# A two-layer hybrid encoder: GLA levels and states half a unit later, the retention's turn back a unit later, one gate tile ahead of attention, and the squares of h in the up pairs

## The chip, the core and the metric

The kernel runs on one core of a Trainium2 chip. The metric is the device time of one execution in microseconds (us). Each number shown is a median of several runs; the profile is of one execution. TensorE (PE) does the matmuls, VectorE (DVE) and ScalarE (ACT) the elementwise work, GpSimd (POOL) some additions and one reduction over partitions, SyncE (SP) issues the DMAs. Each engine takes its own queue in order; engines wait for each other by semaphores.

## The reference

One inference step for 512 prompt rows and 32 sample rows, D = 1024, two layers. Each layer:

```python
hn = rmsnorm(x, norm1_w[l])
qa, ka, va, ga, qb, kb, vb, gb, log_f, qc, kc, vc = project(hn, ...)
Sa, oa = scan_chunks(retention_chunk, 0, qa, ka, va)   # rotary on qa, ka
Sb, ob = scan_chunks(gla_chunk, 0, qb, kb, vb, log_f)  # data-dependent decay
oc = band_attention(qc, kc, vc, rel_bias)              # 8 heads, 8 chunks back
a = groupnorm(oa) * gn_w * silu(ga)
b = rms(ob) * gla_w * silu(gb)
h = x + concat([a, b, oc]) @ w_out
x = h + square(relu(rmsnorm(h, norm2_w) @ w_up)) @ w_down
```

After the last layer there is one more RMSNorm. The layer's states, keys and values are outputs too.

## The kernel before

Everything lies transposed: 128 features on the partitions, T = 544 columns (512 prompt rows and 32 of the sample), in two halves of 272. A matmul in full precision is made of three in fp32r: weights and activations are split into a rounded part and the rest (`whi`, `wlo`, `xhi`, `xlo`), ScalarE makes the rounded part (`split`), VectorE the rest (`rest`). A unit is one weight tile of 128 output columns: 8 blocks of k, times three products, times two halves, 48 matmuls of 272 columns. A half unit is 24 of them.

**Input projection.** 28 units, in the order GLA's k, q, v, retention's k, q, v (units 0 to 11), four times q, k, v of two attention heads (units 12 to 23), and four gate tiles G[0] to G[3] (units 24 to 27). The small work of GLA, retention and attention is laid between half units by hand: `SLOTS` runs over (unit, half), and `PE_STEPS`, `DVE_STEPS` and `ACT_STEPS` say which stages each engine takes at a slot. `stage` exists once for each engine. Stages in `MID` come a quarter unit later on TensorE. The stages: `diag` and six `level` make GLA's scores into Pm; `tok` transposes k or v of GLA or retention; `kv` makes the states S; `out` and `out_s` make the outputs O of prompt and sample; `gn` normalises O; `back` turns O back into oT; `parts` splits q and k of two heads into rounded part and rest (Qs, Kh, Kl), `score` uses them; `heads` transposes v (vtk); `turn`, `pv` follow the softmax. In each slot of half 0 the DVE queue has `unit_out(n - 1)` (reads the last unit out of PSUM), then the stages, then `rest(n + 1)`; ACT has `split(n + 1)` ahead of its stages. TensorE's banks for stages are taken with `take` and released with `give`: `heads` uses banks 0 and 2, `back` 0 to 2, `score` 0 to 2. The rotary tables `nt` are made by VectorE just ahead of unit RK's result (L1134, L1135).

**Gates.** `gate_log`, `gate_exp` (ACT) and `gate_min`, `gate_mul`, `gate_rest` (DVE) give G = G * w * oT * sigmoid(G), one tile after the other, with `gate_out` (ACT) for the rounded part. The first output unit begins with the blocks in `first`.

**Output projection.** 8 units, `residual(i)` adds a result to h; `new_x(i)` and `t_high`, `t_rest` make from it the operands of the up projection (among them the sums xf, t1f, tf, th, tl of a Strassen-like scheme, which takes two up units as a pair with seven half products P1, P5, P2, P6, P3, P7, P4 of 12 matmuls in place of eight); ScalarE squares h (L842) and GpSimd adds the squares into `ssum` (L516).

**MLP.** Four groups of four up pairs (`pair_step`, on TensorE `pair_product`) and eight down units (`down_step`, `down_unit`). `hold_part` (ACT) copies a bank to `hold` before TensorE adds the next part to it; `join` (DVE) adds, `squared_relu` (ACT) and `z_rest` (DVE) make z. The scale of RMSNorm comes only behind the down matmul: GpSimd's `partition_all_reduce` (L522) sums `ssum`, VectorE makes r2 from it in the first down step (L1591, L1596), and `scaled(m, g)` (L1541) multiplies a down unit's result by it. From the third on, a down unit needs the `scaled` of the one two before it, whose bank it takes.

## Time and profile before

| | us |
|---|---|
| median of 3 runs | 1373.68 (1372.53 to 1374.47) |
| the profiled execution | 1371.65 |
| its span, first to last instruction | 1369.5 |
| TensorE busy (matmuls) | 1330.8 (97%) |
| VectorE busy | 968.1 (71%) |
| ScalarE busy | 677.6 (49%) |
| GpSimd busy | 136.6 (10%) |
| mean granted clock of TensorE | 0.990 |

Layer 0 runs to about 695 us. In it the input projection ends near 265, the output projection near 314, the four up pairs of group 0 at 365. Layer 1 repeats it 674 us later. The granted clock is a share of full speed; 1.0 is 2.4 GHz and 0.5 is 1.2 GHz.

### The profile page before, as it was taken

Reading aid. Unit: us, or ns where it says so; the run is one execution under the profiler, and the core shown is the slowest. Engines: PE = TensorE matmul, PEld = TensorE weight load, DVE = VectorE, ACT = ScalarE, POOL = GpSimd, SP = SyncE. Lnnn points to the kernel's source line nnn. Section 1 sums busy time; section 2 is a strip of 40 time slices with the busy share of each in tenths; the row PEclk is TensorE's granted clock in tenths of the full one; section 3 lists DMA queues with packets and bytes.
Section 4 is the critical chain, followed back from the end, with each engine's and each line's share of the span. In section 5 each row is a group of like instructions: output and inputs, shape, how many; then the busy total and the mean of one; then the engine's idle time right before and its main releaser. Section 6 shows DMA issues by size and latency. Waiting matters only on the chain.

```text
span 1369.5 us, 29045 instructions
## 1 busy us (share of the span) xinstructions
PE 1330.8 (97%) x12256; PEld 1291.3 (94%) x12256; DVE 968.1 (71%) x1494; ACT 677.6 (49%) x1165; POOL 136.6 (10%) x99
## 2 busy tenths in 40 slices
PE   9999999998999999999999999999989999999997
PEld 8999889898999999999998989888989999999996
DVE  6975766788758567576659667677896675665846
ACT  5333555645617428256334335556564282461743
POOL 0000000021030120210300000000211202102011
PEclk9999999999999999999999999999999999999998
DMA  7133333222322313323221323432223233231221
GB/s 238 58 100 104 98 109 103 79 86 74 112 91 93 124 62 108 95 77 108 93 65 49 101 86 113 119 109 77 79 87 115 65 112 102 78 124 62 93 78 66
DMA packets 56145, 129.80 MB, mean 95 GB/s; under 512 B 11600, under 2 KB 23504, under 8 KB 56016
## 3 DMA queue, kind: packets, MB, share of 16 engines
q1 hardware_dynamic: 55440, 127.42, 29.4%
q8 instruction: 98, 1.61, 0.5%
q10 hardware_dynamic: 576, 0.52, 0.1%
q14 instruction: 31, 0.25, 0.1%
HBM read 118.48 MB, written 7.21 MB: 92 GB/s over the span
## 4 chain that ended last, share of the span: by engine, by line
PE 82%; DVE 11%; ACT 3%; issue 2%; DMA 0%; DVEq 0%; SPq 0%; ACTq 0%
PE PS L1697 80%; PE PS L1946 1%; DVE wlo L1061 1%; ACT Pr L776 1%; ACT whi L579 1%; DVE QK L1199 1%; DVE Pm L1279 1%; PE PS L1827 1%; DVE F L1186 1%; DVE Pr L1382 0%; DVE xlo L990 0%; DVE h L1469 0%; ACT whi L614 0%; DVE gb L1234 0%; DVE ssum L1000 0%
## 5 line engine op out<-in xcount | busy, mean ns | idle before, releaser
L1697 PE MATMUL PS<-xhi,whi 128*128 128x272 f32 x1408 | 343.7, 296 | 3.4 <-DVE wlo L1061 2.4
L1697 PE MATMUL PS<-xlo,whi 128*128 128x272 f32 x1408 | 334.3, 289 | 0.0
L1697 PE MATMUL PS<-xhi,wlo 128*128 128x272 f32 x1408 | 333.5, 289 | 0.0
L1697 PE MATMUL PS<-zhi,whi 128*128 128x272 f32 x1280 | 267.5, 288 | 0.4 <-DVE wlo L1016 0.4
L1697 PE MATMUL PS<-zlo,whi 128*128 128x272 f32 x1280 | 267.1, 288 | 0.0
L1697 PE MATMUL PS<-zhi,wlo 128*128 128x272 f32 x1280 | 266.2, 287 | 0.0
L1697 PEld LDWEIGHTS PS<-xhi,whi 128*128 128x128 f32 x1408 | 238.1, 190 | 15.5 <-issue 7.2
L1697 PEld LDWEIGHTS PS<-xlo,whi 128*128 128x128 f32 x1408 | 238.8, 190 | 0.0
L1697 PEld LDWEIGHTS PS<-xhi,wlo 128*128 128x128 f32 x1408 | 237.9, 190 | 0.0
L1697 PEld LDWEIGHTS PS<-zhi,whi 128*128 128x128 f32 x1280 | 201.4, 188 | 1.0 <-DVE wlo L1016 0.9
L1697 PEld LDWEIGHTS PS<-zlo,whi 128*128 128x128 f32 x1280 | 201.8, 188 | 0.0
L1697 PEld LDWEIGHTS PS<-zhi,wlo 128*128 128x128 f32 x1280 | 201.6, 188 | 0.0
L526 POOL TENSOR_TENSOR h<-h,sq 128x544 f32<-128x544 f32 x62 | 101.2, 1633 | 597.7 <-DVE sq L1541 597.7
L1541 DVE TENSOR_TENSOR sq<-PS,r 128x544 f32<-128x544 f32 x62 | 44.9, 724 | 127.3 <-PE PS L1697 127.2
L596 ACT ACTIVATE whi<-raw 128x1024 fp32r<-128x1024 f32 x64 | 66.7, 1055 | 124.9 <-PE PS L1697 124.9
L1029 DVE TENSOR_TENSOR wlo<-raw,whi 128x1024 fp32r<-128x1024 f32 x64 | 97.4, 1530 | 35.5 <-ACT whi L596 35.4
L579 ACT ACTIVATE whi<-raw 128x1024 fp32r<-128x1024 f32 x68 | 71.5, 1054 | 101.6 <-PE PS L1697 101.6
L1697 PE MATMUL PS<-th,whi 128*128 128x272 f32 x384 | 112.4, 293 | 7.4 <-issue 7.4
L1697 PE MATMUL PS<-th,wlo 128*128 128x272 f32 x384 | 112.3, 292 | 0.0
L1697 PE MATMUL PS<-tl,whi 128*128 128x272 f32 x384 | 111.6, 291 | 0.0
L614 ACT ACTIVATE whi<-raw 128x1024 fp32r<-128x1024 f32 x64 | 67.4, 1053 | 72.7 <-PE PS L1697 72.7
L1061 DVE TENSOR_TENSOR wlo<-raw,whi 128x1024 fp32r<-128x1024 f32 x64 | 78.0, 1219 | 12.6 <-ACT whi L614 12.5
(259 smaller groups left out, 1911.2 us busy)
## 6 DMA issues: line engine op xcount, KB each, us to landing
raw<-in_wu SPq DMA_DIRECT2D x198, 512.0 KB, 3.5
Bh<-in_bias SPq DMA_DIRECT2D x16, 256.0 KB, 4.0
h<-in_x SPq DMA_DIRECT2D x8, 272.0 KB, 5.1
...
```

The costliest lines, as they stand in the source:

```text
L526: nc.gpsimd.tensor_tensor(h[:, m, :], h[:, m, :], sq[m % 2][:, :], ALU.add) \
L579: nc.scalar.activation(whi[n % SPL][:, :], raw[n % RAW][:, :], ACT.Copy).then_inc(sems["w_hi"], 1)
L596: nc.scalar.activation(whi[slot][:, :], raw[n % RAW][:, :], ACT.Copy).then_inc(sems["w_hi"], 1)
L614: nc.scalar.activation(whi[slot][:, cols], src[:, cols], ACT.Copy).then_inc(sems["p_hi"], 1)
L776: ins = nc.scalar.activation(r, r, ACT.Exp, bias=mx[:, p, i:i + 1], accum_out=rs[:, p, i:i + 1])
L1029: nc.vector.tensor_tensor(wlo[slot][:, :], raw[n % RAW][:, :], f32(whi[slot][:, :]), ALU.subtract) \
L1061: nc.vector.tensor_tensor(wlo[slot][:, cols], src[:, cols], f32(whi[slot][:, cols]), ALU.subtract) \
L1186: ins = nc.vector.tensor_tensor(f.rearrange("p b x h -> p b (x h)"), b.rearrange("p b x h -> p b (x h)"), ref, ALU.subtract)
L1199: ins = nc.vector.tensor_tensor(out[:, :, side, :], f[:, :, side, :], blocks(src, c0, c1, H)[:, :, side, :], ALU.mult)
L1279: ins = nc.vector.copy_predicated(out, m, PS[:, M0 + b0 + p, 0:32 * n] .rearrange("p (s b h) -> p s b h", s=n, h=H))
L1541: nc.vector.tensor_tensor(halves(sq[m % 2]), PS[:, 2 * (m % 2):2 * (m % 2) + 2, 0:HT], halves(r2), ALU.mult).then_inc(sems["unit_read"], 1)
L1697: return nc.tensor.matmul(out, lhsT, rhs, start=start, stop=stop, skip_group_check=True)
```

## The change

In the input projection the six levels, the transposes, states and outputs of GLA and of the retention come half a unit later on all engines, `gn(RET)` at (15, 1), and `back(RET)` from (15, 1) to (16, 1), behind `heads`. A gate tile, G[3], is unit 12, and attention's units are 13 to 24; its stages keep their slots. G[3]'s gate work goes to slots (14, 1) to (17, 1); the other three follow in the order `GATES`. The rotary tables are made at (4, 0). Every slot of VectorE's queue now has the same order (the two exceptions for units 14 and 15 go). Kh1 and Kl1 get memory of their own.

In the output projection ScalarE squares nothing and GpSimd adds nothing; xf comes ahead of xhi, the sums t1f and tf ahead of xlo (`t_sums`), and the first pair's s12 split one step earlier. The squares of h are made by ScalarE (`square_h`) and added by VectorE (`add_square_h`): 0 and 1 in up pair 0, 2 to 4 in pair 3, 5 to 7 in the first down step. GpSimd does the all-reduce after that, and r2 is made in down step 1 ahead of `scaled(0, 0)`.

```diff
-GK, GQ, GV, RK, RQ, RV, AQ, GATE = 0, 2, 4, 6, 8, 10, 12, 24
+GK, GQ, GV, RK, RQ, RV, GATE_B, AQ, GATE = 0, 2, 4, 6, 8, 10, 12, 13, 24
+GATES = (3, 0, 1, 2)
...
 (5, 0): [("diag", GLA)],
-(5, 1): [("level", 0)], (6, 0): [("level", 1)], (6, 1): [("level", 2)],
-(7, 0): [("level", 3)], (7, 1): [("level", 4)], (8, 0): [("level", 5)],
-(8, 1): [("tok", GLA, "v")], (9, 0): [("tok", GLA, "k")], (9, 1): [("kv", GLA)],
-(10, 1): [("out", GLA)], (11, 0): [("out_s", GLA)],
-(11, 1): [("diag", RET)],
-(12, 0): [("tok", RET, "k")], (12, 1): [("tok", RET, "v")], (13, 0): [("kv", RET)],
-(13, 1): [("back", GLA)],
-(14, 0): [("out", RET)], (14, 1): [("out_s", RET)], (15, 1): [("back", RET)],
+(6, 0): [("level", 0)], (6, 1): [("level", 1)], (7, 0): [("level", 2)],
+(7, 1): [("level", 3)], (8, 0): [("level", 4)], (8, 1): [("level", 5)],
+(9, 0): [("tok", GLA, "v")], (9, 1): [("tok", GLA, "k")], (10, 0): [("kv", GLA)],
+(11, 0): [("out", GLA)], (11, 1): [("out_s", GLA)],
+(12, 0): [("diag", RET)],
+(12, 1): [("tok", RET, "k")], (13, 0): [("tok", RET, "v")], (13, 1): [("kv", RET)],
+(14, 0): [("back", GLA)],
+(14, 1): [("out", RET)], (15, 0): [("out_s", RET)],
...
 for _u in range(4):
     _b = 16 + 3 * _u
     PE_STEPS[(_b, 0)] = [("pv_s", _u - 1)] * (_u > 0) + [("score", _u, 0)]
-    PE_STEPS[(_b, 1)] = [("heads", _u)]
+    PE_STEPS[(_b, 1)] = [("heads", _u)] + [("back", RET)] * (_u == 0)
...
-    _steps[(12, 0)] = _steps[(12, 0)] + [("gn", GLA)]
-    _steps[(15, 0)] = [("gn", RET)]
+    _steps[(12, 1)] = _steps[(12, 1)] + [("gn", GLA)]
+    _steps[(15, 1)] = [("gn", RET)]
 GN_PARTS = [(0, 8), (8, 20)]
 ROTARY = {(8, 0): RK, (10, 0): RQ}
...
+assert 5120 + 8 * T <= 12288
+Qs, Kh, Kl = ([at(f"{n}{p}", [P, T], off, F32R) for p, off in enumerate(offs)] for n, offs in (
+    ("Qs", (nt_at[0], r2_at)), ("Kh", (nt_at[1], arena + 3 * Z + 5120)), ("Kl", (ssum_at, arena + 3 * Z + 5120 + 4 * T))))
...
-for m in range(KC):
-    pool.wait_ge(sems["squared"], upto("squared", KC + m + 1))
-    if m:
-        pool.wait_ge(sems["sq_used"], upto("sq_used", m))
-        nc.gpsimd.tensor_tensor(ssum[:, :], ssum[:, :], sq[m % 2][:, :], ALU.add) \
-            .then_inc(sems["sq_used"], 1)
-    else:
-        nc.gpsimd.tensor_scalar(ssum[:, :], sq[0][:, :], 1.0, 0.0, ALU.mult, ALU.add) \
-            .then_inc(sems["sq_used"], 1)
-pool.wait_ge(sems["sq_used"], upto("sq_used", KC))
+pool.wait_ge(sems["sq_added"], upto("sq_added", KC - 1))
...
     by = sm[:, KC + m:KC + m + 1]
     if m < HK:
-        nc.scalar.activation(xhi[:, m, 0:HT], h[:, m, 0:HT], ACT.Copy, scale=by).then_inc(sems["x_hi"], 1)
         if i == 0:
             for r in range(2):
                 act.wait_ge(sems[f"stored{r}"], upto(f"stored{r}", 48 * 2))
         nc.scalar.activation(xf[:, m, :], h[:, m, 0:HT], ACT.Copy, scale=by).then_inc(sems["half_f"], 1)
+        nc.scalar.activation(xhi[:, m, 0:HT], h[:, m, 0:HT], ACT.Copy, scale=by).then_inc(sems["x_hi"], 1)
     else:
         xhi_tile(m, KC)
-    if i >= 2:
-        act.wait_ge(sems["sq_used"], upto("sq_used", i - 1))
-    nc.scalar.activation(sq[i % 2][:, :], h[:, m, :], ACT.Square).then_inc(sems["squared"], 1)
+def square_h(m):
+    if m >= 2:
+        act.wait_ge(sems["sq_added"], upto("sq_added", max(1, m - 2)))
+    else:
+        act.wait_ge(sems["unit_read"], upto("unit_read", N_IN + N_OUT))
+    nc.scalar.activation(sq[m % 2][:, :], h[:, m, :], ACT.Square).then_inc(sems["squared"], 1)
...
+elif j == 0:
+    act.wait_ge(sems["rot_moved"], upto("rot_moved", 16 * 16))
+link(nc.scalar.activation(e[:, :], G[GATES[j]][:, :], ACT.Abs))
 link(nc.scalar.activation(e[:, :], e[:, :], ACT.Exp, scale=-1.0))
...
+    nc.scalar.activation(zhi[:, GATES[j], :], G[GATES[j]][:, :], ACT.Copy).then_inc(sems["cat_hi"], 1)
 for n, half in SLOTS:
     if half == 0:
         split(n + 1)
     for st in ACT_STEPS.get((n, half), []):
         stage(st)
+    if half == 0 and n > GATE + 2:
+        gate_out(n - GATE - 2)
     if half == 0 and n > GATE + 1:
-        gate_out(n - GATE - 2)
-    if half == 0 and n > GATE:
         gate_log(n - GATE - 1)
-    if half == 1 and n > GATE:
+    if half == 1 and n > GATE + 1:
         gate_exp(n - GATE - 1)
+    if (n, half) == (14, 1):
+        gate_log(0)
+    if (n, half) == (15, 1):
+        gate_exp(0)
+    if (n, half) == (17, 0):
+        gate_out(0)
 for m in range(KC):
     if m + 1 < KC:
...
         gate_out(3)
-    else:
+    if m == 6:
+        pair_split(0, "plain")
+        pair_split(0, "s12")
+    if m == 7:
+        pair_split(0, "s4")
+    if m:
         new_x(m - 1)
         t_high(m - 1)
-    if m == 6:
-        pair_split(0, "plain")
-    if m == 7:
-        pair_split(0, "s12")
-        pair_split(0, "s4")
 new_x(KC - 1)
 t_high(KC - 1)
...
         split_down(g, 0)
+    if q == 0:
+        square_h(0)
     hold_part(q, 2)
     if j + 1 < PAIRS:
         pair_split(q + 1, "s12")
         pair_split(q + 1, "s4")
     else:
         split_down(g, 1)
+    if q == 0:
+        square_h(1)
+    if q == PAIRS - 1:
+        square_h(2)
+        square_h(3)
     hold_part(q, 3)
+    if q == PAIRS - 1:
+        square_h(4)
 def down_step(g, m):
     if m == 0:
         for r in range(2):
             squared_relu(PAIRS * g + PAIRS - 1, r)
+        if g == 0:
+            for n in range(5, KC):
+                square_h(n)
...
 elif n in (RK, RQ):
     if n == RK:
-        link(nc.vector.tensor_tensor(nt[0][:, :], cos_sb[:, :], rstd[:, :], ALU.mult))
-        link(nc.vector.tensor_tensor(nt[1][:, :], sin_sb[:, :], rstd[:, :], ALU.mult))
+        dve.wait_ge(sems["turns_set"], upto("turns_set", 2))
     link(out(halves(rot[0]), halves(nt[0])))
     ins = out(halves(rot[1]), halves(nt[1]))
 elif n in (RK + 1, RQ + 1):
     link(out(halves(sq[0]), halves(nt[1])))
     ins = out(halves(sq[1]), halves(nt[0]))
-elif n >= GATE:
-    ins = out(halves(G[n - GATE]), halves(rstd))
+elif n == GATE_B:
+    ins = out(halves(G[GATES[0]]), halves(rstd))
+elif n > GATE:
+    ins = out(halves(G[GATES[n - GATE]]), halves(rstd))
...
 for n, half in SLOTS:
-    if half == 0 and n >= 3 and n != 15:
+    if half == 0 and n >= 3:
         unit_out(n - 1)
-    rest_first = n == 14
-    if half == 0 and rest_first:
-        rest(n + 1)
     for st in DVE_STEPS.get((n, half), []):
         stage(st)
-    if (n, half) == (15, 0):
-        unit_out(n - 1)
-    if half == 0 and not rest_first:
+    if half == 0:
         rest(n + 1)
+    if (n, half) == (4, 0):
+        dve.wait_ge(tables_in, 16 * 8)
+        for t, table in zip(nt, (cos_sb, sin_sb)):
+            nc.vector.tensor_tensor(t[:, :], table[:, :], rstd[:, :], ALU.mult).then_inc(sems["turns_set"], 1)
     if (n, half) in ROTARY:
         rotary(ROTARY[(n, half)])
-    if half == 0 and n > GATE + 1:
+    if half == 0 and n > GATE + 2:
         gate_rest(n - GATE - 2)
-    if half == 1 and n > GATE:
+    if half == 1 and n > GATE + 1:
         gate_min(n - GATE - 1)
         gate_mul(n - GATE - 1)
+    if (n, half) == (15, 0):
+        gate_min(0)
+    if (n, half) == (16, 1):
+        gate_mul(0)
+    if (n, half) == (17, 1):
+        gate_rest(0)
...
     m = OUT_ORDER[i]
     by = sm[:, KC + m:KC + m + 1]
+    if m < HK:
+        dve.wait_ge(sems["half_f"], upto("half_f", m + 1))
+        nc.vector.scalar_tensor_tensor(t1f[:, m, :], h[:, m, HT:T], by, xf[:, m, :], ALU.mult, ALU.subtract) \
+            .then_inc(sems["t1_sum"], 1)
     dve.wait_ge(sems["x_hi"], upto("x_hi", KC + i + 1))
     cols = slice(0, HT if m < HK else T)
     nc.vector.scalar_tensor_tensor(xlo[:, m, cols], h[:, m, cols], by, f32(xhi[:, m, cols]), ALU.mult,
                                    ALU.subtract).then_inc(sems["x_lo"], 1)
+def t_sums(i):
+    m = OUT_ORDER[i]
     if m < HK:
-        dve.wait_ge(sems["half_f"], upto("half_f", m + 1))
-        nc.vector.scalar_tensor_tensor(t1f[:, m, :], h[:, m, HT:T], by, xf[:, m, :], ALU.mult, ALU.subtract) \
-            .then_inc(sems["t1_sum"], 1)
         return
+    dve.wait_ge(sems["unit_read"], upto("unit_read", N_IN + i + 1))
+    by = sm[:, KC + m:KC + m + 1]
     k = m - HK
     if k:
         dve.wait_ge(sems["t_lo"], upto("t_lo", k))
...
             pair_sum(0, k)
     if m == 6:
         pair_rest(0, "plain")
+        pair_rest(0, "s12")
     if m == 7:
-        pair_rest(0, "s12")
         pair_rest(0, "s4")
+t_rest(KC - 2)
 residual(KC - 1)
-t_rest(KC - 2)
+t_sums(KC - 1)
 new_x(KC - 1)
...
     n = down_no(g, m)
     dve.wait_ge(sems["unit_done"], upto("unit_done", n + 1))
-    dve.wait_ge(sems["sq_used"], upto("sq_used", g * KC + (KC + m - 1)))
+    if g * KC + m > 0:
+        dve.wait_ge(sems["sq_used"], upto("sq_used", g * KC + m - 1))
     nc.vector.tensor_tensor(halves(sq[m % 2]), PS[:, 2 * (m % 2):2 * (m % 2) + 2, 0:HT], halves(r2),
                             ALU.mult).then_inc(sems["unit_read"], 1)
+def add_square_h(m):
+    dve.wait_ge(sems["squared"], upto("squared", KC + m + 1))
+    a = sq[0] if m == 1 else ssum
+    if m >= 2:
+        dve.wait_ge(sems["sq_added"], upto("sq_added", m - 1))
+    nc.vector.tensor_tensor(ssum[:, :], a[:, :], sq[m % 2][:, :], ALU.add).then_inc(sems["sq_added"], 1)
 def pair_step(g, j):
...
     rest_down(g, 0)
 join(q, 0)
+if q == PAIRS - 1:
+    add_square_h(2)
+    add_square_h(3)
 if more:
...
 if more:
     pair_rest(q + 1, "s4")
 join(q, 2)
+if q == 0:
+    add_square_h(1)
+if q == PAIRS - 1:
+    add_square_h(4)
...
     z_rest(q, 0)
     z_rest(q, 1)
+    if g == 0:
+        for n in range(5, KC):
+            add_square_h(n)
 for n in DOWN_AHEAD[g].get(m, ()):
     rest_down(g, n)
-if m and (not final(layer, g) or m + 1 < KC):
-    scaled(m - 1, g)
-if m == 0 and g == 0:
+if m == 1 and g == 0:
     dve.wait_ge(sems["ss_all"], upto("ss_all", 1))
     nc.vector.tensor_scalar(r2[:, :], rstd[:, :], 1.0 / D, EPS, ALU.mult, ALU.add) \
...
     dve.wait_ge(sems["r2_steps"], upto("r2_steps", 3))
+if m and (not final(layer, g) or m + 1 < KC):
+    scaled(m - 1, g)
 if g + 1 < GROUPS:
     q = PAIRS * (g + 1)
...
-first, later = (0, 1, 4, 5, 6), (2, 7, 3)
+first, later = (3, 0, 4, 5, 6), (1, 7, 2)
```

## Rows read from the trace of the kernel before

**Rows 1.** Waits of TensorE up to 345 us: total, times, longest
```profile
PE PS L1697 <- issue: 3.7, 1, 3.7
PE PS L1896 <- DVE O L1359: 2.0, 1, 2.0
PE PS L1697 <- DVE Pm L1251: 1.9, 1, 1.9
PE PS L1827 <- DVE Pm L1279: 1.4, 1, 1.4
...
PE PS L1697 <- ACT vtk L769: 0.7, 1, 0.7
...
PE PS L1827 <- ACT ktok L704: 0.5, 1, 0.5
```

**Rows 2.** Stretches: length, busy PE, PEld, DVE, ACT, POOL, clock, DMA share, GB/s
```profile
126.40:157.25 30.85, 28.70 (x312) 27.34 (x312) 21.84 (x43) 13.97 (x30) 0.00 (x0) 0.89 0.28 93
...
314.49:332.39 17.90, 12.84 (x86) 12.21 (x85) 14.96 (x18) 8.92 (x14) 6.63 (x3) 0.90 0.12 43
...
343.56:354.12 10.56, 10.56 (x87) 10.56 (x85) 9.64 (x15) 8.98 (x16) 0.00 (x0) 1.00 0.41 131
801.81:831.18 29.37, 27.23 (x313) 25.98 (x312) 21.83 (x43) 13.97 (x30) 0.00 (x0) 0.94 0.30 95
988.34:1007.14 18.80, 13.73 (x86) 13.09 (x85) 15.87 (x20) 8.92 (x14) 6.18 (x3) 0.82 0.15 49
```

**Rows 3.** Order of time, retention's out to vtk: start, length, engine, line, operation
```profile
126.40 2.02 PE L1697 MATMUL PS<-vtok,Pm 64*64 64x64 f32 x62
133.43 0.39 PE L1697 MATMUL PS<-xhi,whi 128*128 128x272 f32 x1
135.09 1.06 ACT L724 ACTIVATE osq<-O 128x1024 f32<-128x1024 f32 x1 [4.51 <-DVE O L1174]
139.91 0.42 ACT L733 ACTIVATE osq<-O 128x256 f32<-128x256 f32 x1 [3.35 <-DVE O L1174]
142.38 1.56 DVE L1359 TENSOR_TENSOR O<-O,gst 128x512 f32<-128x512 f32 x2
144.67 1.38 DVE L1370 TENSOR_TENSOR Kl<-att_k,Kh 64x512 fp32r<-64x512 f32 x2
146.72 1.22 DVE L1016 TENSOR_TENSOR wlo<-raw,whi 128x1024 fp32r<-128x1024 f32 x1
155.66 0.25 ACT L769 ACTIVATE vtk<-PS 32x128 f32<-32x128 f32 x1
```

**Rows 4.** Groups of instructions: ScalarE's first gate instruction (busy us, mean ns)
```profile
L859 ACT ACTIVATE sq<-G 128x544 f32<-128x544 f32 x8 | 5.2, 649 | 0.0
```

**Rows 5.** Order of time, VectorE in the levels
```profile
63.04 0.72 DVE L1134 TENSOR_TENSOR nt<-cos_sb,rstd 128x544 f32<-128x544 f32 x1 [0.37 <-PE PS L1697]
76.23 1.56 DVE L1279 COPY_PREDICATED Pm<-lm_sb,PS 128x320 f32<-128x320 uint32 x2
```

**Rows 6.** Order of time, VectorE in the output projection
```profile
314.11 0.50 DVE L1482 SCALAR_TENSOR_TENSOR t1f<-h,sm,xf 128x272 f32<-128x272 f32 x1
320.03 1.60 DVE L1489 SCALAR_TENSOR_TENSOR tf<-h,sm,t1f 128x272 f32<-128x272 f32 x1
```

**Rows 7.** Order of time, GpSimd in both layers; in brackets idle time before
```profile
326.95 3.88 POOL L522 PARTITION_ALL_REDUCE rstd<-ssum  x1 [5.63 <-issue]
...
1001.29 3.43 POOL L522 PARTITION_ALL_REDUCE rstd<-ssum  x1 [6.12 <-issue]
```

**Rows 8.** Order of time, start of the first down units
```profile
364.67 0.29 PE L1697 MATMUL PS<-zhi,whi 128*128 128x272 f32 x1
367.64 0.72 DVE L1086 TENSOR_TENSOR zlo<-nt,zhi 128x544 fp32r<-128x544 f32 x1 [1.21 <-ACT zhi L631]
370.20 3.74 DVE L1596 RECIPROCAL r<-r 128x272 f32<-128x272 f32 x2
375.12 0.72 DVE L1541 TENSOR_TENSOR sq<-PS,r 128x544 f32<-128x544 f32 x1
```

More of the change, by code:

```diff
@@ L855, in gate_log @@
                         e = sq[j % 2]
-                        act.wait_ge(sems["unit_read"], upto("unit_read", GATE + j + 1))
+                        act.wait_ge(sems["unit_read"], upto("unit_read", (GATE + j if j else GATE_B) + 1))
                         if j >= 2:
                             act.wait_ge(sems["cat_dve"], upto("cat_dve", j - 1))
-                        link(nc.scalar.activation(e[:, :], G[j][:, :], ACT.Abs))
+                        elif j == 0:
+                            act.wait_ge(sems["rot_moved"], upto("rot_moved", 16 * 16))
+                        link(nc.scalar.activation(e[:, :], G[GATES[j]][:, :], ACT.Abs))
                         link(nc.scalar.activation(e[:, :], e[:, :], ACT.Exp, scale=-1.0))
@@ L1436, in gate_mul @@
                         dve.wait_ge(sems["gate_dve"], upto("gate_dve", 2 * j + 2))
-                        nc.vector.tensor_tensor(G[j][:, :], G[j][:, :], sq[j % 2][:, :], ALU.mult).then_inc(sems["cat_dve"], 1)
+                        g = G[GATES[j]]
+                        nc.vector.tensor_tensor(g[:, :], g[:, :], sq[j % 2][:, :], ALU.mult).then_inc(sems["cat_dve"], 1)
                     def gate_rest(j):
                         dve.wait_ge(sems["cat_hi"], upto("cat_hi", j + 1))
-                        nc.vector.tensor_tensor(zlo[:, j, :], G[j][:, :], f32(zhi[:, j, :]), ALU.subtract) \
+                        i = GATES[j]
@@ L1517, in _ @@
                         residual(m - 1)
+                        t_sums(m - 1)
                         if m >= 2:
@@ L2143, in weight_units @@
         cols += [va + g * P + np.arange(P) for g in range(2)]
+        cols.append(gb + P + np.arange(P))
         for u in range(4):
             cols += [base + u * P + np.arange(P) for base in (qc, kc, vc)]
-        for base in (ga, gb):
-            cols += [base + g * P + np.arange(P) for g in range(2)]
+        cols += [base + np.arange(P) for base in (ga, ga + P, gb)]
         out += [unit(w_in[l][:, c]) for c in cols]
```

25 lines of the change are left out of this document (12 added, 13 removed).

## The prediction

> **What bounds the kernel now.** I read the waits of TensorE first, then the table of stretches, then single rows of the queues around each wait. TensorE is the bound nearly everywhere: where nothing holds it, 84 matmuls of 272 columns take 10.56 us, 0.1257 us each, at granted clock 1.0 [rows 2], so half a unit (24 matmuls) takes 3.02 us and 3.1 with the hand-over to another kind of work. What can move is what stands between the matmuls, and that is a short list per layer [rows 1]: 3.7 us in the first up pair (put to "issue"), 2.0 us before the turn back of the retention's O (L1896), 1.9 and 1.4 us before the first level and before the transposes of gv (both for Pm), 0.5 us for ktok, and three of 0.7 us in the last attention unit, of which one row stands here. The table of stretches gives what these cost in full, with the slower clock that follows some of them [rows 2]: from the retention's `out` to the second score the clock averages 0.89 in layer 0 and 0.94 in layer 1, and the first up pair takes 17.90 and 18.80 us where a pair takes 10.56, at 0.90 and 0.82. Low clock is the 1.2 GHz level, full is 2.4; each spell follows a wait of 2 us or more, none follows those of 1.9 and 1.4.
>
> **Levels and gv's transposes (small gain).** The first level now has half a unit (3.02 us) before it, which covers the 1.9 us. But the two rotary tables, two tensor_tensor of 0.72 us each [rows 5], move ahead of VectorE's cumulative sum, where that engine has almost no gap; so Pm is 1.4 us later and some 0.4 us of wait is left at the first level. The transposes of gv now come after level 5 at the next half. They need the last masked copy. Now it ends at 76.23 + 1.56 = 77.79 [rows 5], and TensorE has come there 1.4 us before, at 76.4; in the new order it comes at 76.4 + 3.1 (the half) - 1.9 (wait gone) + 0.4 = 78.0. The copy ends on a VectorE that has run without a gap; in the new order a subtraction for wlo (1.22 us [rows 3]) and the two rotary sums (0.7 each, by the shape of [rows 5]) come before it, and the 1.44 us of tables are still ahead of everything: 80.6. So a wait of 2.6 us takes the place of 1.4. Sum: 3.3 us of waits become 0.4 + 2.6, a gain of **0.3 us per layer**. Ends: all 3.3 gained, or 3.4 lost if this wait too is followed by a slow spell. The ktok wait goes because ScalarE's weight copy no longer stands before its eight copies: gain **0.4**.
>
> **First up pair (gain).** Squares leave ScalarE's and adds leave GpSimd's queue in the output projection. VectorE's scalar_tensor_tensor of 128x272 takes 1.60 us beside GpSimd's add and 0.50 without it [rows 6]. The last tile's chain now is h, xlo, three sums of 2.6 us, th, wlo copy, hold; only then is P6 allowed to add to P1's bank, because `pair_product` waits for `held`. Without the adds, with s12 split one tile earlier and the sums ahead of xlo, I get h at 315.5 (the last output unit ends with the first pair's start, 314.49 [rows 2]), sums at 316.9, th 317.85, s3 318.9, hold 319.2, against TensorE's arrival at 314.49 + 36 x 0.1257 = 319.0. About 0.5 us of wait is left. Gain 17.90 - 10.56 - 0.5 = **6.8 us** in layer 0 and 18.80 - 10.56 - 0.5 = **7.7 us** in layer 1, slow spells included.
>
> **Last attention unit (gain).** With one gate tile gone from units 24 to 26, ScalarE reaches vtk 2.0 us earlier and VectorE the last normalisation 1.5 us earlier; the three waits of 0.7 [rows 1] go. Gain **2.1 us**.
>
> **First scores (loss).** This is the first large term. Take t0 = start of the retention's `out` (126.40 now). TensorE starts `out_s`' following half at 133.43, t0 + 7.0 [rows 3]. In the new order only two halves lie between that and score(0, 0), since `out` moved half a unit towards it and the turn back went behind it: arrival at 7.0 + 2 x 3.02 + 0.1 = **t0 + 13.2**. The score needs the lower parts of q and k, last on VectorE's list for slot (15, 0). ScalarE ends osq at 135.09 + 1.06, t0 + 9.75 [rows 3]. Now three new things precede its copy of O for the sample: `gate_log(0)`, three instructions of 0.65 (the row has one of the three lines [rows 4]), 2.0 us; the weight copy of unit 16, 1.05 us. The copy, VectorE's adds, a reduction of 1.2, the centring and ScalarE's second osq took 139.91 + 0.42 - 136.15 = 4.2 us [rows 3]: t0 + 16.95. Then the parts, which have no gn before them any more: three copies on ScalarE (1.8 us, each no longer than the 0.65 of [rows 4]) and three subtractions on VectorE (2.1 us, two of them 1.38 [rows 3]): **t0 + 20.85**. TensorE waits **7.7 us**. Behind the parts VectorE still has wlo (1.2), gate_min (1.5), the gn that took from 140.33 to 142.38 + 1.56 = 143.94, 3.4 us without its wait on ScalarE [rows 3], att_v (0.7) and score(0, 0) (1.95); then ScalarE's exps (2.3) and vtk (0.8). Now the way from the parts' end (144.67 + 1.38) to vtk's end (155.66 + 0.25) takes 9.9 us [rows 3]; I take 11.9. Both `heads` and the turn back, which now follows it and needs vtk read out of its bank, hang on this: the turn back starts at t0 + 32.75 and the second score at + 1.25 + 1.55 = t0 + 35.6. The same work took 30.85 us in layer 0 and 29.37 in layer 1 with one more half in it [rows 2]. Loss 35.6 - 27.75 = **7.9 us** and 35.6 - 26.25 = **9.4 us**. The gone 2.0 us wait is inside this. Ends: if the parts came by t0 + 13.2, the region would gain 5; if gn and gate_min also delay the second chain fully, it loses 2 more.
>
> **r2 in the down units (loss).** This is the second large term. Now the sum of squares is complete at 321.3 and nobody needs it before the first reciprocal at 370.20 [rows 7, 8]. In the new order squares 5 to 7 follow the last relu on ScalarE. With D = 364.67, the first down unit's start [rows 8]: two more squares before the last hold and two adds on VectorE delay the last z_lo from 367.64 + 0.72 [rows 8] to 370.2 (0.3 us of wait for the last k block); the adds end at 372.4 (D + 7.7). Then GpSimd: the all-reduce began 5.63 and 6.12 us after the last add although that engine had nothing else, and took 3.88 and 3.43 us [rows 7]: 9.5 us, ready at 381.9. Then VectorE: scale 0.4, two reciprocals 3.74, scaled(0) 0.72 [rows 8]: 386.85. The third down unit needs that and is reached at D + 96 x 0.1257 + 0.3 = 377.0. Wait **9.9 us**, with the 0.3 a loss of **10.2 us** per layer. VectorE stands in line for `ss_all` in that time and only scaled(0) and later wlo are behind it. Ends: 4.3 us if the 5.6 us can be spent before the last add; 12 if the wait in front of it costs once more.
>
> The Trainium skill (GPSIMD Engine Reference, Architecture, Instruction dispatch) says that the first call to a freshly loaded GpSimd kernel additionally pays some 6 us with no visible instruction. By that rule read strictly only layer 0 would pay, and the loss in layer 1 would be 4.6 us; the trace has the gap in both layers, 5.63 and 6.12 us, and decides.
>
> **Slow spells after the new waits.** The spell in the first up pair and that after the turn back are in the numbers above. The 9.9 us wait should bring one (the pairs' wait of 3.7 did in both layers): 2.5 us. The waits for `heads` and the turn back, together over 5 us, another, partly under the next wait: 1.5 us. **4 us** per layer.
>
> **The sum.** Layer 0: -0.3 - 0.4 - 6.8 - 2.1 + 7.9 + 10.2 + 4 = +12.5. Layer 1: -0.3 - 0.4 - 7.7 - 2.1 + 9.4 + 10.2 + 4 = +13.1. The profiled run took 1371.65 us (span 1369.5): 1397.3. The median of the runs shown is 2.0 above it: **1399 us**, with its own range 1388 to 1410.
>
> **Rivals.** (1) The 5.6 us gap before the all-reduce is spent while GpSimd waits. For it: GpSimd is idle for 40 us before. Against it: the gap began only after the last add in both layers. 2 x 5.6 less: 1388. Chance 0.13. (2) One of the two large waits is absent, since I have misjudged a queue: without the first scores' 1399 - 20 = 1379, without r2's 1399 - 25 = 1374. Both end near the old time. Chance 0.13. (3) The other side: VectorE and ScalarE run ahead in both places. Mechanism: osq and the parts come by t0 + 13.2 and r2 by D + 12.4, as each chain is mostly hand-overs that overlap; then only the removed waits and spells count: 1399 - 20 - 25 = 1354. It decides from the point where the parts are ready 7.6 us sooner than I add up; rows 3 speak against it, because each link waits for the one before. Chance 0.08. (4) The change doesn't do what it says in the first pair: the hold still comes after th and s3, TensorE waits as before: 1399 + 14.5 = 1413. Chance 0.05. (5) The forecast: 0.61.
>
> **Range and chances.** 8 in 10 reach from 1374 to 1409: it leaves out (3), (4) and the edges. This kernel's measurement tells 0.2% (2.7 us) from no change. Faster: 0.08 and part of (2): 0.10. Within: 0.04. Slower: 0.86.
>
> **What would show each step.** In the waits of TensorE after: a wait of 7 to 8 us before the first matmul on Kh and Qs for a subtraction on Kl, one of about 4 before att_v's transposes, one of 9 to 10 us in the down units for VectorE's sq, about 2.6 us before gv's transposes; no wait of 3.7 in the first pair, whose stretch should be near 11 us. GpSimd's all-reduce should start 5.6 us after the last ssum. The prediction is wrong if the two long waits are absent, or if the gap before the all-reduce lies before the last add.

## The result, and the profile after

The changed kernel takes **1382.03 us** (median; 1380.91 to 1382.4) against 1373.97 us before: a ratio of 1.0062, 95% interval 1.005 to 1.0074. It is slower, as forecast, but by 8 us and not by 25. The profiled execution took 1381.87 us, span 1380.1 us. Two medians below leave out one execution each, which ran at a lower clock (1828.72 us at 0.654, 1529.28 us at 0.885).

TensorE is still busy nearly all the time, so I read its waits first (engine, line, what it waited for: us in total, times, longest).

The waits of TensorE in the changed kernel:

```profile
PE PS L1752 <- DVE Kl L1389: 14.5, 2, 7.4
PE PS L1752 <- DVE sq L1578: 9.9, 2, 4.9
PE PS L1882 <- DVE Pm L1298: 3.9, 2, 2.0
PE PS L1963 <- DVE mx L1401: 2.9, 2, 1.5
PE PS L1951 <- ACT vtk L762: 2.4, 2, 1.2
...
PE PS L1882 <- ACT ktok L697: 1.0, 2, 0.5
...
PE PS L1752 <- DVE Pm L1270: 0.4, 2, 0.2
```

Against [rows 1], both new large waits are there: for the lower parts of K before the first scores (7.12 and 7.42 us) and for `scaled` in the down units (4.94 us in both layers). The wait in the first up pair and those in the last attention unit are gone. The wait for ktok is not. The wait for `scaled` is half of what I forecast.

Stretches of the changed kernel: from the retention's `out` to the second score (that of the next half unit) in both layers, the four up pairs of group 0 in both, and 10 us behind the wait for `scaled` (us, busy us and instructions of each engine, granted clock, DMA):

```profile
129.79:165.15 35.36, 25.49 (x289) 23.94 (x288) 21.68 (x44) 15.43 (x33) 0.00 (x0) 0.90 0.30 93
808.82:844.18 35.36, 25.34 (x288) 24.01 (x288) 21.68 (x44) 15.43 (x33) 0.00 (x0) 0.86 0.30 91
319.97:362.35 42.38, 42.38 (x339) 42.28 (x337) 37.43 (x55) 34.52 (x56) 0.00 (x0) 1.00 0.35 105
999.00:1041.38 42.38, 42.38 (x338) 42.28 (x337) 37.42 (x55) 34.51 (x56) 0.00 (x0) 1.00 0.31 100
379.73:389.73 10.00, 10.00 (x64) 10.00 (x65) 4.01 (x5) 1.06 (x1) 3.54 (x3) 0.78 0.35 107
```

The same four pairs in the kernel before:

```profile
314.49:364.67 50.18, 44.72 (x338) 43.90 (x337) 42.19 (x58) 35.08 (x57) 6.63 (x3) 0.97 0.31 95
988.34:1038.80 50.46, 45.39 (x338) 44.75 (x337) 42.20 (x58) 35.24 (x57) 6.18 (x3) 0.93 0.27 90
```

From the starts of these stages in both traces each term of the sum can be measured (layer 0 / layer 1, us; where the half unit of 3.1 us changed sides it is taken out):

| stretch | before | after | change | forecast |
|---|---|---|---|---|
| layer's start to the retention's `out` | 105.42 / 105.43 | 108.79 / 107.24 | +0.3 / -1.3 | -0.7 |
| `out` to second score | 30.85 / 29.37 | 35.36 / 35.36 | +7.6 / +9.1 | +9.4 / +10.9 |
| second score to output projection | 107.63 / 107.55 | 105.20 / 105.20 | -2.4 | -2.1 |
| output projection | 49.61 / 49.61 | 49.62 / 49.62 | 0 | 0 |
| four up pairs | 50.18 / 50.46 | 42.38 / 42.38 | -7.8 / -8.1 | -6.8 / -7.7 |
| first down unit to the layer's end | 331.71 / 330.70 | 339.23 / 338.72 | +7.5 / +8.0 | +12.7 |
| sum | | | +5.2 / +5.4 | +12.5 / +13.1 |

The first row of layer 0 is in part chance: in the ten kernels here that have the new slots this stretch takes 107.2 to 107.3 us in 14 of 20 layers and 108.8 to 108.9 in six, five of them in layer 0.

Two thirds of the miss lie in one row, the down units. GpSimd's queue there shows why. Line L515 is the all-reduce; the second column is the duration, the bracket is the idle time before and what ended it. The changed kernel, VectorE's last three adds and two weight rests first:

```profile
367.66 2.38 DVE L1587 TENSOR_TENSOR ssum<-ssum,sq 128x544 f32<-128x544 f32 x3
370.05 4.55 DVE L1047 TENSOR_TENSOR wlo<-raw,whi 128x1024 fp32r<-128x1024 f32 x2
370.18 4.39 POOL L515 PARTITION_ALL_REDUCE rstd<-ssum  x1 [366.88 <-DVE ssum L1587]
382.60 2.65 POOL L519 TENSOR_TENSOR h<-h,sq 128x544 f32<-128x544 f32 x2 [8.03 <-issue]
```

All instructions of that line in the changed kernel (after the colon the durations in ns, then first and last start in us); POOLq is GpSimd's queue, and MODIFY_POOL_CONFIG an instruction of it that carries the all-reduce's line and that I read as its preparation:

```profile
L515 POOLq MODIFY_POOL_CONFIG  x4: 4/6/7, 3.3 to 692.8; - x4
```

The same in the kernel before:

```profile
L522 POOLq MODIFY_POOL_CONFIG  x4: 8/10/11, 321.3 to 995.4; - x4
```

VectorE's last add ended at 370.04 and the all-reduce began 0.14 us later; in [rows 7] it began 5.63 and 6.12 us after the last add. Before, MODIFY_POOL_CONFIG stood behind GpSimd's own adds (321.3 us, the end of the last one). After, nothing stands ahead of it but the memsets at the layer's start (3.3 us), so by this reading whatever takes 5.6 us was over long before the add. The runs below test it. This was rival 1, which I gave 0.13.

### The profile page after: what moved, and what is told of

Same layout as the page of the kernel before. It is cut to its first block, busy times and chain, and to the rows that moved or that the text cites. A ratio compares the mean times of both kernels' runs of the same rounds, so it can differ in the third digit from the quotient of the medians.

```text
span 1380.1 us, 29043 instructions
## 1 busy us (share of the span) xinstructions
PE 1331.7 (96%) x12256; PEld 1293.2 (94%) x12256; DVE 962.0 (70%) x1508; ACT 678.2 (49%) x1165; POOL 109.5 (8%) x83
## 4 chain that ended last, share of the span: by engine, by line
PE 84%; DVE 10%; ACT 3%; issue 2%; DMA 0%; DVEq 0%; SPq 0%; ACTq 0%
PE PS L1752 82%; PE PS L2001 1%; DVE F L1205 1%; DVE QK L1218 1%; DVE Pm L1298 1%; DVE wlo L1047 1%; ACT whi L572 1%; PE PS L1882 1%; DVE wlo L1034 1%; DVE r L1649 1%; DVE xlo L1008 0%; DVE gb L1253 0%; DVE ssum L1018 0%; ACT Pr L769 0%; DVE ssum L1587 0%
## 5 line engine op out<-in xcount | busy, mean ns | idle before, releaser
L1752 PEld LDWEIGHTS PS<-zhi,whi 128*128 128x128 f32 x1280 | 203.3, 190 | 11.7 <-issue 10.2
L519 POOL TENSOR_TENSOR h<-h,sq 128x544 f32<-128x544 f32 x62 | 97.3, 1570 | 524.4 <-DVE sq L1578 508.4
L1047 DVE TENSOR_TENSOR wlo<-raw,whi 128x1024 fp32r<-128x1024 f32 x64 | 101.6, 1598 | 33.9 <-ACT whi L589 33.9
L607 ACT ACTIVATE whi<-s 128x1024 fp32r<-128x1024 f32 x64 | 53.7, 843 | 67.5 <-PE PS L1752 67.0
```

The lines of the kernel that those rows point to most:

```text
L519: nc.gpsimd.tensor_tensor(h[:, m, :], h[:, m, :], sq[m % 2][:, :], ALU.add) \
L607: nc.scalar.activation(whi[slot][:, cols], src[:, cols], ACT.Copy).then_inc(sems["p_hi"], 1)
L1047: nc.vector.tensor_tensor(wlo[slot][:, :], raw[n % RAW][:, :], f32(whi[slot][:, :]), ALU.subtract) \
L1752: return nc.tensor.matmul(out, lhsT, rhs, start=start, stop=stop, skip_group_check=True)
```

## The experiments

Times are medians; the kernel before ran beside each on the same chip (1373.46 to 1373.67). "Changed" is 1382.03.

### Where the 5.6 us lie: three runs

A copy on GpSimd between the last add and the all-reduce:

```
 pool.wait_ge(sems["sq_added"], upto("sq_added", KC - 1))
+nc.gpsimd.tensor_scalar(ssum[:, :], ssum[:, :], 1.0, 0.0, ALU.mult, ALU.add) \
+    .then_inc(sems["sum_copied"], 1)
+pool.wait_ge(sems["sum_copied"], upto("sum_copied", 1))
 nc.gpsimd.partition_all_reduce(rstd[:, :], ssum[:, :], P, RADD).then_inc(sems["ss_all"], 1)
```

> The changed kernel with one more GpSimd instruction, a copy of ssum onto itself (0.7 us by the tensor_scalar of that shape in the trace of before), between the last add of squares and the all-reduce. Theory (the gap of 5.6 us lies wherever the instruction before the all-reduce ends; with nothing ahead of it the gap is spent inside the wait): the all-reduce begins some 5.6 us after the copy, TensorE's wait in the down units grows from 4.94 to about 11.2 us in both layers, time 1382.0 + 2 x 6.3 = 1394.6. Rival (the gap is gone since VectorE, not GpSimd, makes the adds, or is paid once only): the wait grows by 0.7 to 5.7 us in both layers or in one, time 1383.4, or 1389 with one layer paying.

1396.62 us (1395.92 to 1397.48), 14.6 above the changed kernel. GpSimd in this kernel:

```profile
370.52 1.65 POOL L515 TENSOR_SCALAR ssum<-ssum 128x544 f32<-128x544 f32 x1 [367.22 <-DVE ssum L1590]
378.74 3.43 POOL L518 PARTITION_ALL_REDUCE rstd<-ssum  x1 [6.56 <-issue]
```

The gap is back, 6.56 and 6.66 us in the two layers, and the wait for `scaled` is 12.1 and 12.2 us. The copy took 1.65 us, not 0.7; VectorE worked beside it. The rival is out: it is not a matter of which engine adds, and both layers pay.

Then a memset of 16 columns that touches nothing of the sum, behind the fifth of the seven adds:

```
+pool.wait_ge(sems["sq_added"], upto("sq_added", 5))
+nc.gpsimd.memset(spare[:, :], 0.0)
 pool.wait_ge(sems["sq_added"], upto("sq_added", KC - 1))
```

> The changed kernel with a memset of 16 columns on GpSimd that waits for the fifth of the seven adds of squares (that add ended at 368.4 us, the last at 370.04). Theory (after any ordinary instruction GpSimd needs 5.6 to 6.6 us before it can start the all-reduce, whatever engine made the adds, and this time runs beside the wait for the last add): the all-reduce begins at 368.5 + 5.6 to 6.6 = 374.1 to 375.1 instead of 370.2, the wait for r2 is 9 to 10 us in both layers, time 1382 + 2 x 4.4 = 1391. Rival (the gap counts from the instruction that touches ssum, or comes from the wait on an add alone): wait 4.94 as in the changed kernel, 1382.

and behind the fourth (4 in place of 5):

> The same memset, one add earlier (the fourth add ended at 363.96 us, 6.1 us before the last). Theory: the gap is over by 369.7 to 370.7, so the all-reduce is at most 0.5 us late and the wait for r2 5.0 to 5.5 us: 1382 to 1383. Rival (every ordinary instruction after the start of the layer brings the whole gap back behind the last add): wait of 10.5, time 1393.

1388.03 us (1387.67 to 1389.08) and 1382.05 us (the changed kernel's time). GpSimd with the memset behind five adds:

```profile
367.56 0.12 POOL L515 MEMSET spare<- 128x16 f32 x1 [364.27 <-DVE ssum L1589]
373.42 3.43 POOL L517 PARTITION_ALL_REDUCE rstd<-ssum  x1 [5.74 <-issue]
```

and behind four:

```profile
364.52 0.12 POOL L515 MEMSET spare<- 128x16 f32 x1 [361.22 <-DVE ssum L1589]
370.67 4.40 POOL L517 PARTITION_ALL_REDUCE rstd<-ssum  x1 [6.03 <-DVE ssum L1589]
```

With five the all-reduce begins 5.74 us after the memset (5.97 in layer 1), and the label says "issue": nothing that the profile shows was missing. The wait is 8.3 us, a little less than I expected because the all-reduce itself took 3.43 us and not 4.39. With four, the last add ended at 370.53 and the all-reduce starts 0.14 us behind it; the gap is covered. So after each kind of ordinary instruction tried here (add, copy, memset) GpSimd needed 5.6 to 6.7 us before it started this one, and that time runs beside the wait for its input.

### The down term: squares moved

The squares go earlier (ScalarE: 2 in pair 1, 3 in pair 2, 4 to 7 in pair 3), all adds but the last ahead of the down units:

```
+if q in (1, 2):
+    square_h(q + 1)
 if q == PAIRS - 1:
-    square_h(4)
+    square_h(6)
+    square_h(7)
...
 join(q, 3)
+if g == 0:
+    add_square_h(7)
 z_rest(q, 0)
```

> The changed kernel with the squares earlier: 2 in pair 1, 3 in pair 2, 4 to 7 in pair 3, and all adds but the last before the down units, the last between the last join and the z rests. Theory (the wait of 4.94 us and the slow spell behind it are what the down term is made of): the last add ends about D + 1.5 us instead of D + 7.7, the all-reduce (4.4), r2 (4.2) and scaled (0.7) are done by D + 10.9, before TensorE's arrival at D + 12.45; no wait and no spell, 7.3 us less per layer: 1367. Rival (VectorE, full in pairs 1 and 2, or ScalarE gets late and TensorE waits in the pairs, or the z rests, 0.7 us later, hold the first down unit): the gain is eaten, 1375 to 1382.

1373.35 us (1372.32 to 1375.21): 8.7 less, not 15. The wait for `scaled` is gone, and the rival's is there (TensorE's wait, and ScalarE's square 6 with its wait for an add):

```profile
PE PS L1753 <- DVE zlo L1104: 4.1, 2, 2.1
...
362.77 0.66 ACT L840 ACTIVATE sq<-h 128x544 f32<-128x544 f32 x1 [1.52 <-DVE ssum L1587]
```

Squares 6 and 7 wait for adds and stand ahead of ScalarE's last relu: each hand-over between the two engines holds z back. In the next kernel each add stands where VectorE's queue has to wait anyway (add 2 at the end of pair 2, 3 behind a z rest, 4 and 5 behind join 0, 6 and 7 behind join 3), and r2 stands ahead of the weight rest of down step 1:

> The changed kernel with the squares once more in the pairs (2 in pair 1, 3 in pair 2, 4 to 7 in pair 3), but each add of VectorE in a place where its queue waits for another engine, the last two after the last join, and r2 ahead of the weight rest of down step 1. In the run squares_in_pairs the wait for r2 was gone and one of 2.1 us for the last z rest had come in its place. Theory (that wait came from the hand-overs of squares 6 and 7, which held the last relu back, and nothing else was lost): no wait for z, last add at D + 3.0, scaled(0) at D + 12.5, wait for it 0 to 1 us, 6.5 to 7.3 us per layer less than the changed kernel: 1367 to 1369. Rival (TensorE loses in this place to something that does not hang on the order of squares): as squares_in_pairs, 1373.

1367.33 us (1366.65 to 1368.15). VectorE in this kernel (first down unit at 362.53):

```profile
363.13 1.55 DVE L1588 TENSOR_TENSOR ssum<-ssum,sq 128x544 f32<-128x544 f32 x2
...
369.70 3.74 DVE L1653 RECIPROCAL r<-r 128x272 f32<-128x272 f32 x2
373.47 0.72 DVE L1579 TENSOR_TENSOR sq<-PS,r 128x544 f32<-128x544 f32 x1
```

The last add ends at D + 2.2, `scaled(0)` at D + 11.7, before TensorE's arrival at D + 12.4. The stretch from the first down unit to the layer's end is 332.35 us against 339.23 changed and 331.71 before. The squares' place in the change cost 7.5 and 8.0 us in the traces, and all but 0.6 us in layer 0 and 0.9 in layer 1 of it was avoidable; by the medians the new places give back 14.7 us.

### The first scores: three runs

`gate_log(0)` on ScalarE from (14, 1) to (15, 0), behind the parts:

> The changed kernel with ScalarE's three instructions of the first gate tile behind the parts of the first scores instead of ahead of the copy of O for the sample. Theory (all of ScalarE's and VectorE's links up to the parts are one chain): the parts come 2.0 us earlier, TensorE's wait before the first scores goes from 7.1 and 7.4 to 5.1 and 5.4 us, and the second score comes 2.0 us earlier too: 1378. Rival (something beside that chain sets the parts, or the second chain over gn and att_v is not moved by it): wait and time hardly change, 1380 to 1382.

1377.42 us (1375.25 to 1378.6), 4.6 less. The waits before the first scores are 5.3 and 5.5 us. From the layer's start to the first score layer 1 takes 126.01 us in place of 127.97: the 2.0 us of three instructions, as the chain says. ScalarE in the changed kernel shows the chain itself:

```profile
138.48 1.06 ACT L717 ACTIVATE osq<-O 128x1024 f32<-128x1024 f32 x1 [4.51 <-DVE O L1193]
139.45 0.64 ACT L859 ACTIVATE sq<-G 128x544 f32<-128x544 f32 x1
...
141.38 1.04 ACT L572 ACTIVATE whi<-raw 128x1024 fp32r<-128x1024 f32 x1
142.44 0.38 ACT L721 ACTIVATE O<-PS 32x256 f32<-32x256 f32 x1
146.17 0.42 ACT L726 ACTIVATE osq<-O 128x256 f32<-128x256 f32 x1 [3.36 <-DVE O L1193]
146.50 0.61 ACT L749 ACTIVATE Qs<-att_q 64x512 fp32r<-64x512 f32 x1
```

The parts (L749) stand behind a square (L726) that waits 3.36 us for VectorE's centring, though they need nothing of it. So the second kernel puts them ahead of it, on VectorE too, and the gate work three units later:

```
 .then_inc(sems["outs_act"], 1)
+if st[1] == RET:
+    stage(("parts", 0, 0))
 act.wait_ge(sems["outs_dve"], upto("outs_dve", 2 * (st[1] + 1)))
...
-if (n, half) == (14, 1):
+if (n, half) == (17, 1):
     gate_log(0)
```

> The changed kernel with the parts of the first scores right behind the addition of O for the sample (ahead of its squares and means), and the whole gate work of the first gate tile three units later, slots and turn back as changed. Theory (two chains, first parts, then gn, att_v, exps and vtk): TensorE's wait before the first scores falls from 7.1 and 7.4 to 1.5 us, the wait before att_v's transposes grows from 1.5 to 3.8, vtk's stays at 1.2; the second score comes 4.7 us earlier per layer: 1372. Rival (one chain only, the parts): all 5.7 us per layer and the slow spell behind them are gained: 1368 or less. Second rival (the place in the half units itself costs it): 1378 or more.

1372.28 us, 9.8 less. In layer 1 the second score comes 4.65 us earlier after the layer's start (expected 4.7). TensorE in layer 0 of this kernel:

```profile
143.85 0.47 PE L1756 MATMUL PS<-Kh,Qs 128*128 128x512 f32 x1 [1.50 <-DVE Kl L1393]
147.26 0.82 PE L1756 MATMUL PS<-xhi,whi 128*128 128x272 f32 x2 [1.90 <-DVE wlo L1036]
156.51 1.07 PE L1955 MATMUL PS<-ident,O 128*128 128x128 f32 x8 [1.03 <-ACT vtk L764]
```

The first wait is 1.50 us as worked out; the second chain stops TensorE not before att_v's transposes but at the weight rest (`wlo`) that stands in VectorE's queue with it. Sum right, place wrong. The first rival (all 5.7 gained) is out: there are two chains.

The third kernel takes the shift back (levels, states, outputs, gn and turn back in the slots of before, and VectorE's other order at units 14 and 15 with them), and leaves the gate tile and the tables' new place. From its edit:

```
...
-(14, 0): [("back", GLA)],
-(14, 1): [("out", RET)], (15, 0): [("out_s", RET)],
+(13, 1): [("back", GLA)],
+(14, 0): [("out", RET)], (14, 1): [("out_s", RET)], (15, 1): [("back", RET)],
```

> The changed kernel with levels, transposes, states, outputs and gn in the slots of before and the turn back at (15, 1) again; gate tile, tables at (4, 0), output projection and squares stay as changed. Theory (the scores term is right): from the retention's out to the second score it takes what it took before, 30.85 and 29.37 us with one more half unit in it, 7.6 and 9.1 us less than now; against it, the first level waits 3.3 us instead of 0.2 while the 2.0 us before gv's transposes shrink to about 1.4, some 2.5 us more per layer: 1382 - 16.7 + 5 = 1370. Rival (the gate tile and the copies ahead of it cost what I put down to the shift): the wait before the scores stays at several us, 1378 to 1385.

1372.84 us (1369.42 to 1373.7), 9.2 less where I expected 12. The waits of TensorE in this kernel:

```profile
PE PS L1755 <- DVE sq L1581: 9.8, 2, 4.9
PE PS L1954 <- DVE O L1378: 7.8, 2, 3.9
PE PS L1755 <- DVE Pm L1270: 6.4, 2, 3.2
```

The wait before the scores is gone and the first level waits 3.2 us, as expected (1.9 us in [rows 1] and again below, where the tables go back to their place: the early tables cost 1.3). But the turn back waits 3.9 us, where [rows 1] has 2.0: the 2.0 us of `gate_log(0)` now stand in ScalarE's queue between the second `osq` and gn. That was missing in my expectation.

### The first pair: order or GpSimd's adds

Squares on ScalarE and adds on GpSimd back in the output projection, the new order of the sums kept. Of the edit only ScalarE's part is shown; GpSimd's adds and r2 in down step 0 come back as before:

```
+if i >= 2:
+    act.wait_ge(sems["sq_used"], upto("sq_used", i - 1))
+nc.scalar.activation(sq[i % 2][:, :], h[:, m, :], ACT.Square).then_inc(sems["squared"], 1)
```

> The changed kernel with the squares on ScalarE and their adds on GpSimd back in the output projection, r2 again ready long before; the order of the sums, of xf and of the first pair's splits stays as changed. The down term (wait of 4.94 and the spell, 7.5 and 8.0 us in the traces) goes for certain. Theory (GpSimd's adds slow VectorE, 1.60 against 0.50 us for the same instruction, and that made most of the wait in the first pair): some 2.5 us of wait and a spell come back, 5 us of the 7.8 gained per layer: 1382 - 15.5 + 10 = 1376.5. Rival (the new order alone made the gain in the first pair): no wait there, 1366.5.

1372.92 us (1371.58 to 1374.69), between the two. Its pairs in layer 0:

```profile
320.66:366.00 45.34, 43.49 (x339) 42.44 (x337) 40.19 (x55) 33.30 (x54) 7.14 (x3) 1.00 0.32 100
```

45.34 us against 50.18 before and 42.38 changed: of the 7.8 us, 4.8 come from the order and the earlier split, 3.0 from the adds. Waits of 0.5 us and less are left, none long, and the clock stays at 1.00; I had expected a slow spell. The slower VectorE is seen in one instruction, xlo of 128x544 (busy us, mean ns), here beside GpSimd's add (313.11 to 314.81 us; xlo runs from 313.51 to 315.39):

```profile
L1501 DVE SCALAR_TENSOR_TENSOR xlo<-h,sm,xhi 128x544 fp32r<-128x544 f32 x1 | 1.9, 1883 | 0.0
```

and in the changed kernel, where GpSimd stands still:

```profile
L1509 DVE SCALAR_TENSOR_TENSOR xlo<-h,sm,xhi 128x544 fp32r<-128x544 f32 x1 | 0.8, 786 | 0.0
```

The Trainium skill (SBUF — State Buffer, section "SBUF: two separate sides") says that an instruction of VectorE with two inputs in SBUF and one of GpSimd that reads SBUF hold one port pair in turn, for the whole instruction, and the other stands still. This trace agrees: xlo, 0.79 us alone, ends 0.58 us after the add's end, and has lost 1.1 us.

### Putting it together

> What I would keep: slots of levels, states and outputs and turn back as in before, one gate tile ahead of attention but its gate work three units later, tables ahead of unit RK's result as in before, the output projection as changed, the squares as in squares_woven. Theory (terms add): against before it has only the gains, first pair 7.8 us, last attention unit 2.3, at most 0.5 us for r2: 1373.5 - 2 x 9.6 = 1354. Rival (the gains of the pair or of the last attention unit hang on the shift, or the early unit of G costs VectorE elsewhere): 1360 or more.

**1350.85 us** (1349.94 to 1352.93), a ratio of 0.984 to the kernel before, 95% interval 0.9823 to 0.9858: faster than both kernels. Its longest waits:

```profile
PE PS L1960 <- DVE O L1379: 4.0, 2, 2.0
PE PS L1761 <- DVE Pm L1271: 3.8, 2, 1.9
PE PS L1891 <- DVE Pm L1299: 2.3, 2, 1.2
```

These are the waits of [rows 1] without the pair's and the last unit's. It is 3 us better than the sum I made; in layer 0 the stretch from `out` to the second score is 29.39 us where it was 30.85 before (as much as layer 1 takes), which gives 1.5 of them. By layer 1, which shows no such gain, that is chance of the clock.

Then this kernel with one edit, the turn back behind `heads`:

```
-(14, 0): [("out", RET)], (14, 1): [("out_s", RET)], (15, 1): [("back", RET)],
+(14, 0): [("out", RET)], (14, 1): [("out_s", RET)],
...
-    PE_STEPS[(_b, 1)] = [("heads", _u)]
+    PE_STEPS[(_b, 1)] = [("heads", _u)] + [("back", RET)] * (_u == 0)
```

> old_slots_squares_woven with one edit: the turn back of the retention's O at (16, 1), behind the transposes of att_v, as in the change. It takes this part of the change alone. Theory (a trade): the wait of 2.0 us for O goes, and in its place TensorE waits some 1.5 us for ScalarE to read vtk out of the bank that the turn back takes, since vtk comes behind the exps, and up to 1 us before att_v's transposes: 1349 to 1352. Rival (the wait for O was all that stood there, and vtk is early enough when the parts are early): 2.0 us and the slower clock behind it are gained in each layer, 1345. Other rival (VectorE's gn stays in the way of att_v and the first maxima): 1353 or more.

1355.66 us (1353.35 to 1356.67): 4.8 us slower. That is outside the range I expected and in the last rival's (1353 or more), which put the loss to VectorE's gn ahead of att_v; the wait is not there. TensorE waits here, and the second row is its stretch from the first to the second score:

```profile
147.87 0.76 PE L1761 MATMUL PS<-Kh,Qs 128*128 128x512 f32 x1 [3.46 <-DVE Kl L1390]
...
147.87:158.89 11.02, 10.94 (x72) 10.27 (x72) 6.94 (x15) 4.31 (x15) 0.00 (x0) 0.85 0.36 103
```

The same stretch in old_slots_squares_woven:

```profile
147.68:155.53 7.85, 7.85 (x64) 7.75 (x62) 5.92 (x14) 5.77 (x14) 0.00 (x0) 1.00 0.29 89
```

It no longer waits for O. The parts of K stand behind gn on VectorE in either kernel. The turn back, some 1.8 us with a wait of 2.0 ahead of it, had stood in front of the first scores and covered that; taken away, the wait moves there and is longer. From `out` to the first score the move gains 1.7 us (19.79 for 21.54), and between the two scores it loses 3.2 us in layer 0 and 3.9 in layer 1: the turn back's 1.4 us, and a clock of 0.85 and 0.77 where it was 1.00. It is no trade with vtk at all: twelve matmuls of the half unit cover vtk. In the traces the edited part costs 1.4 and 2.1 us. Another 1.5 us of the difference between the two profiled executions lie ahead of `out` in layer 0 (106.54 against 105.03 us), where the kernels are the same; so in the traces the edit itself cost some 3.5 us, and how much of the 4.8 is chance stays open.

At last the changed kernel with both repairs:

> The changed kernel with both repairs: parts first and gate work three units later (measured alone: 1372.5, 9.6 us less than the changed kernel) and the squares woven (alone: 1367.3, 14.7 us less). Theory (the two terms lie in different stretches and add): 1382.0 - 9.6 - 14.7 = 1357.7, some 7 us above old_slots_squares_woven, which is what the half unit shift itself costs. Rival (they share something, such as a slow spell of the clock): 1360 or more.

1359.08 us (1358.08 to 1360.88), 1.4 above the sum, so the terms add nearly. The 8.2 us between this and old_slots_squares_woven are what the half unit shift costs together with its turn back, the early tables, VectorE's order and the parts' place, in which the two kernels differ too. How they divide was not tried; the turn back's place cost 4.8 us (3.5 in the traces) in the other kernel.

## Why the prediction was right or wrong

For the slow spells, stretches of the changed kernel: from gv's transposes on in both layers, from the first score to att_v's transposes, and from there to the second score (the third number from the end, 0.74 and so on, is the granted clock; a mean below 1.00 mixes its levels of 1.2 and 2.4 GHz):

```profile
79.83:86.50 6.67, 6.67 (x43) 6.63 (x44) 4.87 (x5) 1.46 (x3) 0.00 (x0) 0.74 0.42 102
760.41:767.10 6.69, 6.69 (x56) 6.69 (x57) 4.88 (x5) 2.70 (x6) 0.00 (x0) 1.00 0.44 103
150.53:158.81 8.28, 6.78 (x32) 6.40 (x33) 7.47 (x20) 3.71 (x7) 0.00 (x0) 0.70 0.19 63
158.81:165.15 6.34, 5.13 (x40) 4.65 (x40) 4.03 (x6) 4.30 (x14) 0.00 (x0) 1.00 0.39 96
```

- **Levels and gv.** Right in the waits (0.2 and 1.95 for 0.4 and 2.6). The wait of 1.95 us is followed by a clock of 0.74 over 6.67 us in layer 0 and by 1.00 in layer 1, hence +0.3 and -1.3. It isn't the layer that decides: squares_back_in_projection has the spell in both layers (0.75 and 0.75), squares_in_pairs in neither. That no spell follows waits of 1.9 and 1.4 us, as I had read from two layers, was luck of the one trace. The **ktok** wait (0.5) stayed: ScalarE's weight copy was not what held it. What does was not tried.
- **First up pair.** Right; no wait is left where I allowed 0.5, so the gain was 1.0 and 0.4 us larger. Rival 4 is out. That GpSimd's adds were the cause is true for 3.0 of 7.8 us only.
- **Last attention unit.** Right (2.4 for 2.1).
- **First scores.** Right link by link: the parts at t0 + 20.6 (forecast 20.85), TensorE there at 13.6 (13.2), the second score at 35.36 in both layers (35.6). Each removed link gave its own duration back. The wait before att_v's transposes, named as a sign with about 4 us, was 1.5: TensorE came there late, through the spell below.
- **r2 in the down units: the step that failed.** I had the last add at D + 7.7 (measured 7.69) and r2 with `scaled(0)` at 4.9 us (4.97). Between them I set a gap of 5.6 us and 3.9 us for the all-reduce; it was 0.14 and 4.39. The all-reduce took 4.39 because VectorE had begun a weight rest 0.13 us before it (last section). So the wait is 9.9 - 5.5 + 0.5 = 4.9 us. The three GpSimd runs show the reason: the gap follows GpSimd's own last ordinary instruction. My ground against rival 1 (the gap began only after the last add in both layers) was no evidence, since in the kernel before the last add *was* that instruction. The Trainium skill (GPSIMD Engine Reference, Architecture, Instruction dispatch) calls it the load of a kernel's code, paid by the first call after it is freshly loaded, some 6 us without a visible instruction. The 5.62 to 6.66 us in these runs agree. What I made of it, that only layer 0 pays, doesn't: each switch from ordinary instructions seen in these runs pays, in both layers, but it can be paid in the shade of a wait.
- **Slow spells.** 2.2 to 2.4 us behind the r2 wait (0.78 and 0.76 over 10 us), as forecast (2.5). The 1.5 us behind `heads` and the turn back did not come: from 158.81 to 165.15 the clock is 1.00. There is a spell behind the long wait before the scores (0.70 over 8.28 us), but it ends in the next wait, for `mx`, and so shortens that instead of costing time.
- **The sum.** Of the 7.3 and 7.7 us per layer that I was too high, 5.2 and 4.7 are the r2 term, 1.8 the stretch of the scores, mostly that spell; the rest is the pair, the levels and the last attention unit. Two more us of the forecast's number were none of the change: I added them because the profiled execution before lay 2.0 us under its median, and the one after lies at its median (1381.87 for 1382.03).
- **The rivals.** 1382 lies nearer to rival 2's numbers (1379 and 1374) than to rival 1's 1388, but rival 2 is out, since both long waits are there. Rival 1's mechanism came true; its number was 6 us too high for the same terms that made the rest of the sum too high.
